# Attention's loads moved from SyncE's and ScalarE's queues to GpSimd's queue

## The edit

ScalarE's early loads go. GpSimd asks for the first three quarters of head 0 and its queries after the last query projection, for the last quarter and the decay rows of head 0 after the latents, and only then for the query up-projection weights `wuqn` and `wuqp`; after the end of the input projection follow the first rotary table, all of head 1, the output gain, the second table and the loads of heads 2 to 9, then those of heads 10 to 15 between the loads of the output projection's weights. In attention SyncE keeps the stores and the loads of the mixer's inputs.

```diff
--- before.py
+++ after.py
@@ -1041,11 +1041,6 @@
                     ac.activation(out=vst[:, v, 0:344], in_=banks[BANK[n[0]]][:, 0:344], func=AF.Identity, scale=rs).then_inc(*ac_in.up(("bank", n[0])))
                     ac.wait_ge(*pe_in.at(("acc", n[2])))
                     ac.activation(out=vst[:, v, 688:1024], in_=banks[BANK[n[2]]][:, 0:336], func=AF.Identity, scale=rs).then_inc(*ac_in.up(("bank", n[2])))
-                elif kind == "early" and d["part"] != 3:
-                    ac.wait_ge(*pe_in.at(("acc", LAST_Q)))
-                    tile_loads(ac, d["part"] // 4, d["part"] % 4)
-                    if d["part"] == 2:
-                        q_load(ac, 0)
                 elif kind == "seam":
                     ac.wait_ge(*dv_in.at("z"))
                     ac.activation(out=lpos, in_=z, func=AF.Exp, scale=-1.0).then_inc(*ac_in.up("expz"))
@@ -1441,6 +1436,10 @@
             po.wait_ge(*l_rope.at("rope"))
             for h in range(8):
                 po.dma_start(wfq[:, h], w_fq[h]).then_inc(*l_wfq[h].landed("w"))
+            po.wait_ge(*pe_in.at(("acc", LAST_Q)))
+            for i in range(3):
+                tile_loads(po, 0, i)
+            q_load(po, 0)
             po.wait_ge(*pe_in.at(("acc", AFTER_V7)))
             po.dma_start(wkv, w_kv).then_inc(*l_upw[1].landed("up"))
             for t in range(NT):
@@ -1457,11 +1456,13 @@
                     po.memset(cbr.rearrange("p s q -> p (s q)"), 0.0).then_inc(*po_z.up("ones"))
                     po.wait_ge(*pe_in.at(("acc", K7_6)))
                     po.dma_start(wkn, w_kn).then_inc(*l_upw[0].landed("up"))
-                    po.dma_start(wuqn, w_uqn).then_inc(*l_upw[2].landed("up"))
-                    po.dma_start(wuqp, w_uqp).then_inc(*l_upw[3].landed("up"))
                 if t % 2 == 0:
                     po.wait_ge(*s_lat.at(LAT_OF["ql", t]))
                     po.dma_start(qnt[:, t // 2], QNT[t // 2]).then_inc(*l_qnt[t // 2].landed("l"))
+            tile_loads(po, 0, 3)
+            head_loads(po, 0)
+            po.dma_start(wuqn, w_uqn).then_inc(*l_upw[2].landed("up"))
+            po.dma_start(wuqp, w_uqp).then_inc(*l_upw[3].landed("up"))
             po.wait_ge(*pe_in.at(("acc", END_IN)))
             for j in range(len(STORES)):
                 if STORES[j][0] == "kpe":
@@ -1476,6 +1477,22 @@
             po.memset(kpeT[64:128, :], 0.0).then_inc(*po_z.up("zeros"))
             po.dma_start(kpeT[0:64, :], KPE).then_inc(*l_kpe.landed("k"))
 
+            def table_load(g):
+                for j, rows in enumerate(((0, 0, 0, 0), (2, 1, 2, 1))):
+                    for i, ri in enumerate(rows):
+                        po.dma_start(cq[g % 2][i * 32:(i + 1) * 32, j], ROPE[ri][:, g * 1024:g * 1024 + 512]).then_inc(*l_cq[g % 2].landed(g))
+
+            table_load(0)
+            head_loads(po, 1)
+            po.dma_start(gout, g_out.partition_broadcast(128)).then_inc(*l_gout.landed("g"))
+            table_load(1)
+            for d in ATT:
+                if d["kind"] == "heads" and d["hi"] < 10:
+                    head_loads(po, d["hi"])
+                elif d["kind"] == "qtab" and 1 <= d["g"] < 3:
+                    po.wait_ge(*dv_at.at(("qp", 3, d["g"] - 1)))
+                    table_load(d["g"] + 1)
+
             def wo_load(ct, half):
                 po.dma_start(wo[ct][half], w_out[ct][:, half * 8:(half + 1) * 8]).then_inc(*l_wo[ct][half].landed("wo"))
 
@@ -1494,6 +1511,8 @@
             for k in range(8):
                 po.wait_ge(*pe_at.at(("pv", [u["id"] for u in UNITS if u["hi"] == 8 + k][14])))
                 wo_load(k % 4, 1 - k // 4)
+                if k < 6:
+                    head_loads(po, 10 + k)
             po.wait_ge(*pe_ff.at(("mixed", 13)))
             gate_load(0, 0)
             gate_load(0, 1)
@@ -1556,11 +1575,9 @@
             fox, h, sl = hh >= 8, hh % 8, hi % 2
             if hi >= 2:
                 q.wait_ge(*pe_at.at(("pv", LAST_UNIT[hi - 2])))
-            if hi >= 2:
+            if hi >= 1:
                 for i in range(4):
                     tile_loads(q, hi, i)
-            elif hi == 1:
-                tile_loads(q, 1, 3)
             if hi >= 1:
                 q_load(q, hi)
             if fox:
@@ -1612,8 +1629,6 @@
                     sp.wait_ge(*dv_in.at(("bank", d["uses"][0])))
                     dst = KTF[h][:, t * 512:(t + 1) * 512] if kind == "K" else QTF[h][:, (t // 2) * 512:(t // 2 + 1) * 512]
                     sp.dma_start(dst, kst[:, j % 4]).then_inc(*s_k[j % 4].landed(STORES[j]))
-                elif kind == "early" and d["part"] == 3:
-                    tile_loads(sp, 0, 3)
                 elif kind == "cb":
                     sp.wait_ge(*dv_in.at("cparts"))
                     sp.dma_start(CB, cparts).then_inc(*s_cb.landed("cb"))
@@ -1624,23 +1639,10 @@
                 a = (8 + j) % 16
                 sp.dma_start(x1[j % 8], x_own[a * 128:(a + 1) * 128, :]).then_inc(*l_x1[j % 8].landed(("x", j)))
 
-            def table_load(g):
-                for j, rows in enumerate(((0, 0, 0, 0), (2, 1, 2, 1))):
-                    for i, ri in enumerate(rows):
-                        sp.dma_start(cq[g % 2][i * 32:(i + 1) * 32, j], ROPE[ri][:, g * 1024:g * 1024 + 512]).then_inc(*l_cq[g % 2].landed(g))
-
-            sp.wait_ge(*pe_in.at(("acc", END_IN)))
-            head_loads(sp, 0)
-            head_loads(sp, 1)
-            sp.dma_start(gout, g_out.partition_broadcast(128)).then_inc(*l_gout.landed("g"))
-            table_load(0)
-            table_load(1)
 
             for d in ATT:
                 kind = d["kind"]
-                if kind == "heads":
-                    head_loads(sp, d["hi"])
-                elif kind == "tr" and d["u"]["g"] == 0:
+                if kind == "tr" and d["u"]["g"] == 0:
                     hi = d["u"]["hi"]
                     sp.wait_ge(*dv_at.at(("side", d["use"])))
                     sp.dma_start(OTS_v[:, d["u"]["hh"]], OTh[:, hi % 2].rearrange("p (j t) -> p j t", j=8)).then_inc(*s_OT[hi % 2].landed(hi))
@@ -1649,9 +1651,6 @@
                             sp.wait_ge(*s_OT[sl].at(6 + sl))
                         sp.wait_ge(*pe_at.at(("pv", LAST_UNIT[8])))
                         OT_load(0, 1)
-                elif kind == "qtab" and 1 <= d["g"] < 3:
-                    sp.wait_ge(*dv_at.at(("qp", 3, d["g"] - 1)))
-                    table_load(d["g"] + 1)
                 elif kind == "v" and d["hf"] == 1:
                     n = d["t"] * 4 + d["blk"]
                     sp.wait_ge(*ac_at.at(("side", d["use"])))
```

## The program it belongs to

```python
h = rms_norm(x, g_attn_norm[l])
proj = h @ w_in[l]
q_lat, kv_lat, k_rope, fq, fk, fv, f_logit = jnp.split(proj, split_idx, axis=-1)
# MLA heads
q = (rms_norm(q_lat, g_q_lat[l]) @ w_uq[l]).reshape(B, S, MLA_HEADS, QK_NOPE + QK_ROPE)
kv = (rms_norm(kv_lat, g_kv_lat[l]) @ w_ukv[l]).reshape(B, S, MLA_HEADS, QK_NOPE + V_HEAD)
o_mla = block_attention(q_mla, k_mla, v_mla, 1.0 / math.sqrt(QK_NOPE + QK_ROPE), CHUNK)
# FoX heads
log_f = jax.nn.log_sigmoid(f_logit + b_forget[l])
c = jnp.cumsum(log_f.transpose(0, 2, 1), axis=-1)
o_fox = block_attention(q_fox, k_fox, v_fox, 1.0 / math.sqrt(FOX_HEAD_DIM), 1, c)
# merge, output projection, FFN
mixed = jnp.concatenate([rms_norm(o_mla, g_out_mla[l]), rms_norm(o_fox, g_out_fox[l])], axis=-1)
x = x + mixed @ w_out[l]
h2 = rms_norm(x, g_ffn_norm[l])
x = x + (jax.nn.silu(h2 @ w_gate[l]) * (h2 @ w_up[l])) @ w_down[l]
```

## Baseline

| | |
|---|---|
| median of 3 executions | 3812.44 us |
| lowest execution | 3811.5 us |
| profiled execution | 3815.86 us, span of its slowest core 3814.3 us |
| spans of the 8 cores | 3794.4 to 3814.3 us |
| mean granted clock by core | 0.986 to 0.988 |
| busy: PE, DVE, ACT, POOL | 3631.3 (95%), 954.1 (25%), 1030.2 (27%), 178.8 us (5%) |
| GpSimd's queue (q0) | 171.23 MB, 44928 packets |
| SyncE's queue (q1) | 207.00 MB, 206456 packets |
| ScalarE's queue (q10) | 5.80 MB, 8880 packets |

### Its profile

The page is one execution under the profiler, slowest core; times in us unless marked ns, Lnnn a source line. Parts: engine busy times, 40 slices in busy tenths (PEclk is TensorE's granted clock), DMA queues, the critical chain, the costliest instruction groups (busy, mean ns, idle before and its releaser), DMA issues.

```text
span 3814.3 us, 54295 instructions; the slowest of 8 cores (3794.4 to 3814.3 us)
## 1 busy us (share of the span) xinstructions
PE 3631.3 (95%) x21102; PEld 1876.8 (49%) x21477; DVE 954.1 (25%) x1604; ACT 1030.2 (27%) x1593; POOL 178.8 (5%) x326
## 2 busy tenths in 40 slices
PE   3999999988899999999999999999999999999999
PEld 1455545445565666664444444444444444444444
DVE  1323222224555532335541110010003111100003
ACT  1121111126777866762330000000001000000001
POOL 0000000020000000000000000001000000001000
PEclk8999999999999999999999999999999999999999
DMA  9622222264444334326524444436347644445543
GB/s 195 129 81 83 81 83 81 84 146 128 106 119 121 90 74 99 95 65 218 172 54 86 75 77 78 78 61 117 65 83 212 152 75 76 78 78 96 95 76 105
DMA packets 260511, 387.52 MB, mean 102 GB/s; under 512 B 147816, under 2 KB 192104, under 8 KB 247144
## 3 DMA queue, kind: packets, MB, share of 16 engines
q0 software_dynamic: 44928, 171.23, 26.2%
q1 hardware_dynamic: 206456, 207.00, 18.5%
q10 hardware_dynamic: 8880, 5.80, 0.7%
HBM read 462.29 MB, written 88.18 MB: 144 GB/s over the span
## 4 chain that ended last, share of the span: by engine, by line
PE 90%; DMA 3%; ACT 2%; issue 2%; SPq 2%; DVE 1%; ACTq 0%; DVEq 0%
PE bank L88 89%; ACT arena L94 2%; SPq L121 2%; DMA arena<-xT 1%; DMA s_ktm<-arena 1%; PE bank L91 1%; DMA arena<-s_rope 1%; DMA s_cb<-arena 0%; DVE arena L103 0%; DVE arena L100 0%; DVE arena L109 0%; DVE arena L106 0%; ACTq L121 0%; ACT L94 0%; DMA s_rope<-arena 0%
## 5 line engine op out<-in xcount | busy, mean ns | idle before, releaser
L88 PE MATMUL bank<-arena 128*128 128x512 bf16 (+5 forms) x20589 | 3606.5, 333 | 166.1 <-ACT arena L94 86.8
L88 PEld LDWEIGHTS bank<-arena 128*128 128x128 bf16 x20964 | 1847.9, 99 | 1897.6 <-issue 230.3
L94 ACT ACTIVATE arena<-bank 128x1024 bf16<-128x1024 f32 (+4 forms) x528 | 410.6, 778 | 1429.2 <-PE bank L88 1412.9
L94 ACT ACTIVATE arena<-bank,arena 128x512 bf16<-128x512 f32 (+4 forms) x712 | 390.6, 634 | 396.6 <-PE bank L88 393.7
L94 ACT ACTIVATE arena<-arena 128x512 bf16<-128x512 f32 (+6 forms) x202 | 170.4, 846 | 892.8 <-DVE arena L103 604.6
L103 DVE TENSOR_TENSOR arena<-arena,bank 128x512 bf16<-128x512 f32 x176 | 121.1, 688 | 1077.7 <-PE bank L88 1077.7
L103 DVE TENSOR_TENSOR arena<-bank,arena 128x258 f32<-128x258 f32 (+3 forms) x252 | 144.6, 588 | 801.1 <-PE bank L88 770.5
L109 DVE SCALAR_TENSOR_TENSOR arena<-bank,arena 128x512 f32<-128x512 f32 (+1 forms) x224 | 160.2, 731 | 218.8 <-PE bank L88 200.2
L103 DVE TENSOR_TENSOR arena<-arena 128x512 f32<-128x512 f32 (+7 forms) x281 | 173.5, 639 | 21.6 <-ACT arena L94 4.0
L100 DVE COPY arena<-bank 128x258 f32<-128x258 f32 (+3 forms) x155 | 61.1, 408 | 294.0 <-PE bank L88 229.0
L109 DVE SCALAR_TENSOR_TENSOR arena<-arena 128x2048 bf16<-128x2048 f32 (+3 forms) x39 | 80.2, 2070 | 52.0 <-ACT arena L94 51.7
(11 more groups left out here) (26 smaller groups left out, 123.3 us busy)
## 6 DMA issues: line engine op xcount, KB each, us to landing
arena<-w_gate POOLq DMA_DIRECT2D x88, 512.0 KB, 5.6
arena<-w_up POOLq DMA_DIRECT2D x88, 512.0 KB, 5.6
arena<-w_down POOLq DMA_DIRECT2D x88, 512.0 KB, 6.1
arena<-xT SPq DMA_DIRECT2D x32, 1024.0 KB, 6.4
arena<-x_own SPq DMA_DIRECT2D x16, 1024.0 KB, 11.6
out<-arena SPq DMA_DIRECT2D x15, 1024.0 KB, 4.2
s_ktf<-arena SPq DMA_DIRECT2D x64, 128.0 KB, 2.4
s_vf<-arena SPq DMA_DIRECT2D x32, 256.0 KB, 3.0
```

The lines of the kernel that those rows point to most:

```text
L88: return self if self.e is None else self.e.matmul(out, lhsT=lhsT, rhs=rhs, start=start, stop=stop)
L94: return self if self.e is None else self.e.activation(**kw)
```

## Measured

Run time stayed within half a per cent, up by 0.19%.

The change made the kernel slightly slower: 3821.24 us median against 3813.48 us for the kernel before in the same series, a ratio of 1.0019 with a 95% interval of 1.0011 to 1.0027. In some executions of every kernel the cores of one half of the chip run at a lower granted clock and longer; ratios and comparisons here leave these out; the medians of the others are 3820.6 and 3813.2 us. The profiled execution's slowest core has a span of 3820.1 us; the mean of the eight cores' spans is 3812.2 us against 3804.7 us.

A forecast was written before the change was run, and what follows sets the result against it. TensorE was taken to set the time at attention's start and in its first eight heads, stopping only for late transfers or staging buffers. 5 + 25 - 3 + 6 = 33 us off 3812.4 gave 3779 us, 8 in 10 between 3757 and 3808.

The forecast's parts named there:

- the decay rows: Start of attention: decay store lands in 4 to 8 us instead of 16.23, giving back 5 of TensorE's 11.1 us wait.
- the stops behind VectorE: Start of attention and first eight heads: of TensorE's 29.8 us lost behind VectorE copies, 25 us are taken back.
- later arrivals: Attention start: weights, table and head 1 arrive nearer to their use through one queue, costing 3 us of new waits.
- a higher clock: Stretch with the stop, clock 0.66 before: with TensorE fed, the clock counts for 6 us.
- with SyncE only storing, the four staging buffers turn over at once: Attention: key stores no longer queue behind loads, so the 12.9 us seam stop and head-change stops should go.
- Head 1's early loads: Attention start: removing these and 2 MB of query weights from ahead of the decay store lets it land in 4 to 8 us.
- The gain that I looked for at the head changes: Head changes in attention: stops such as the 8.51 us one should go, within the 25 us taken back.
- The slower outcome that I named: Seam and six head changes: slow GpSimd issue and late deliveries, 20 us plus 5 us each, outweigh 41 saved; 3825 us.

## Looking back

### Why the prediction was wrong

The forecast was 3779 us, 33 us faster; the kernel became about 7 us slower (ratio 1.0019, 1.0011 to 1.0027). The forecast added up the decay rows (5 us less waiting), the stops behind VectorE (25 less), later arrivals (3 more) and a higher clock (6 less).

**Main cause.** Taking the loads out of SyncE's queue does not take them out of the stores' way, for both queues use the same 16 DMA engines (together 101 to 103% of these 16 in the stretches that follow). While both queues have work, they move packet for packet: 598 and 598, 245 and 245, 517 and 520, 747 and 747 in four stretches of 10 us. GpSimd's packets hold 3.4 to 6.2 KB, those of the stores of projected values 256 B, so SyncE's stores got 4 to 10% of the engines and landed when the loads had drained. The Trainium skill states the turns in "DMA: Bandwidth & Descriptors", section "Queues, rings and completion order": each DMA engine goes round robin between the queues with work, a whole packet at a time. The equal counts agree with it, where a packet is what the profile counts: one piece of 256 B in SyncE's queue (0.15 MB in 598). At the start of attention the stores of projected values took 29.3 to 44.5 us to land, and the issue of the last of them held SyncE for 14.87 us; before they took 3.5 to 5.5 us to land, but were issued only after SyncE's own loads. The first store of projected keys, behind them, was therefore issued as late as before (44.7 us after the decay store, 45.8 before) and landed in 14.55 in place of 3.07 us. TensorE's stop for it grew from 12.8 to 24.0 us. With the value stores alone laid out in 2 KB pieces, no load moved, it was 7.3 us.

**The failed step: "with SyncE only storing, the four staging buffers turn over at once."** This was worth 25 of the 33 us. I had read the VectorE wait for key stores as a place in SyncE's queue, since the loads stood in it. They were gone, and the stores landed no sooner. At the load of head 3 the key store was issued 1.1 us ahead of TensorE's stop before and 6.4 us ahead of it after, but took 15.35 us to land in place of 8.56, and the stop went from 8.51 to 9.92 us. Heads 2 and 5, the two with such stops, took 65.2 and 65.6 us before and 67.6 and 63.5 us after. That it is the burst was shown by letting GpSimd ask for one load at a time: 56.4 and 58.8 us, the stop at head 3's load 0.67 us, attention 11.8 us shorter than in the changed kernel and 4.2 us shorter than before (one profiled execution each). The gain that I looked for at the head changes existed, but the move alone did not give it; the move with pacing did. Pacing in SyncE's queue was not tried, and a gain of the whole kernel over the one before is not shown.

**The term for late arrivals, 3 us, was mis-sized.** At the start of attention the DMA engines are full: they were 0.95 to 1.07 busy in every 5 us from 840 to 885 us. The change brought three quarters of head 1 (1.5 MB) and the last quarter of head 0 (0.5 MB) into this stretch, which had been asked for before 821 us. With head 1's three quarters asked for early again, the engines were 0.89 busy from 790 to 800 us in place of 0.48, the decay store came no later (831.8 us), and head 0 ended 6.0 us sooner (90.7 in place of 96.7; 88.2 before). So head 0's loss of 8.5 us, which is the whole loss of the kernel, comes for 6.0 us from the 1.5 MB. What makes the other 2.5 us was not isolated.

**The decay rows: right in direction, smaller in size.** Head 1's early loads, which I counted as standing in front of the decay store, did not: the last of them was issued at 804.2 us and took at most 13.7 us to land, and the decay store was issued at 832.75 us. I forecast the store to land in 4 to 8 us and 5 us less waiting. It landed in 8.14 us instead of 16.23, and the waits for the decay rows and for head 0's last quarter, which now arrives as late as they do, fell from 10.8 to 7.5 us. But this is a trade, not a gain: with the query weights put back ahead, these waits are 20.5 us and the stop behind the stores 10.3 us, 30.8 us in sum against 31.5 us.

**The clock, 6 us: did not come.** It hung on TensorE being fed. The granted clock at 870 to 890 us was 0.60 and 0.72 at 890 to 910 us, against 0.66 and 1.00 before; TensorE had just stood still for 24.56 us. In four 5 us stretches of that stop, 875 to 895 us, the granted clock was 0.50 of full speed, the 1.2 GHz level.

**What was right.** The input stage, the MLA heads, the mixer and the FFN kept their times: from the last transposes of head 15 to the end 2074.1 against 2074.4 us. The slower outcome that I named, 3825 us, lies near the measured 3821 us, but by luck: it blamed GpSimd's slow issue of 256-byte-piece loads and late deliveries, with stops at six head changes, and its own sum (50 us of stops less 41 saved) gives 3821 and not 3825. Such an issue does cost twice as much, 0.90 us against 0.43 us on SyncE, but four of them take 3.6 us per head, and they do not set the time: the same issues, spread out, gave the kernel with the shortest mean span (3800.6 us). Heads 1 to 15 together did not become longer.

**A second limit behind the first.** With the first stores landing sooner, the output gain became the next wait: 10.5 us in the kernel with the 2 KB value stores, 19.8 us in the one that asked for head 1 and the gain only after four key stores had landed. Each of these kernels stayed within 0.3% of the one before.

### What to carry to other kernels

When a wait reads "for a store", look not only at what stands ahead of it in its queue, but at what all queues have in flight: the engines are shared, and another queue's large packets held back a store of small pieces at least as long here as the loads ahead of it in its own queue did (stops of 24.0 and 12.8 us). Before moving a burst of loads to another queue, try asking for them one at a time, or giving the store fewer and larger pieces: each of these shortened the stops here (9.92 to 0.67 us, 24.0 to 7.3 us), and the move did not. Neither was shown to make the kernel faster than the one before. In the stretch in which the DMA engines were already full, changing the order only chose who waits (31.5 and 30.8 us in sum), and taking 1.5 MB out of it, to where the engines were 0.48 busy, gave 6.0 us.

### What the runs showed of the hardware

I had not expected the exchange between two queues to be so exact, 747 packets against 747 and 517 against 520, whatever their size. Nor does a full engine say how much it moves: from 850 to 865 us in the changed kernel the engines were 1.00 to 1.03 busy at 146 to 169 GB/s, and 1.07 busy at 276 GB/s from 875 to 880 us. The issuing engine feels it too: SyncE's DMA instruction for a value store, 0.37 us at its shortest, took up to 16.10 us while such stores were in flight, and the stores behind it were issued only afterwards; in 2 KB pieces each of the four took 0.32 us.
